# Forward transform of the long convolutions split by residues of the tokens, on two sets of four PSUM banks

### What does this kernel compute?

```python
def fft_long_conv(u, kf, d):
    L = u.shape[1]
    uf = jnp.fft.rfft(u, n=2 * L, axis=1)
    y = jnp.fft.irfft(uf * kf[None], n=2 * L, axis=1)[:, :L]
    return y + u * d.astype(jnp.float32)

def hyena(hy, conv_w, conv_b, kf, hy_bias):
    u = short_conv(hy, conv_w, conv_b).astype(jnp.float32)
    v, x1, x2 = jnp.split(u, HY_ORDER + 1, axis=-1)
    gates = (x1, x2)
    z = v
    for o in range(HY_ORDER):
        z = gates[o] * fft_long_conv(z, kf[:, o], hy_bias[o])
    return z.astype(hy.dtype)
...
mix = group_rms_norm(jnp.concatenate([attn, hyo], -1), mix_norm_g[l])
h = layer_norm(alpha * h + mix @ w_out[l], ln1_g[l], ln1_b[l])
ffn = peer(h, peer_wq[l], peer_subkeys[l], peer_u[l], peer_v[l])
h = layer_norm(alpha * h + ffn, ln2_g[l], ln2_b[l])
```

### Which lines change?

Tokens are sorted by their residue modulo 4, in the order 0, 2, 1, 3. The residues 0 and 2 of the even tokens are each transformed at 128 base frequencies alone (4 products for a block), and the sum and the difference of the two give the lower and the upper frequencies; the odd residues keep their 8 products. A forward step is now a whole block of 256 channels, in four banks, and the eight banks are two such sets. Per block ScalarE copies 1024 elements of a partition, GpSimd makes the sum and the difference (`fold_even`), and VectorE folds them with the odd part in four operations. A block of forward products has 12 products where two pieces had 16. The own rows get a table of their own, and the sets' new order moves the first products with W_out behind the second `mixing.back`. Copying, square and root of the first own rows come behind the last copy on ScalarE.

```diff
-                        positions = slice(t // 2 + 2 * P * (t % 2), 2 * P * (t % 2 + 1), 2)
+                        positions = slice(LongConvs.RESIDUES[t], T, TT)
                         mm = pe.transpose(conv_ps[:, t * P:(t + 1) * P], conv[:, i % RING, positions],
...
-    STEPS = [("piece", m) for m in range(6)] + [("back", 0), ("piece", 6), ("piece", 7), ("back", 1), ("piece", 8),
-                                                ("piece", 9), ("back", 2), ("piece", 10), ("piece", 11), ("back", 3)]
-    STEPS += [("piece", 12), ("own", 0), ("piece", 13), ("piece", 14), ("piece", 15)]
-    SETS = 4
-
-    READS = [("piece", m) for m in range(5)] + [("back", 0), ("piece", 5), ("piece", 6), ("piece", 7), ("back", 1),
-                                                ("piece", 8), ("piece", 9), ("back", 2), ("piece", 10), ("piece", 11),
-                                                ("back", 3)] + [("piece", m) for m in range(12, 16)]
-
-    def __init__(self, s, work, dft, idft, G, Y, acc, z_tok, x1_tok, dft_landed, g_landed):
+    BLOCKS = 2 * HY // UNIT
+
+    RESIDUES = (0, 2, 1, 3)
+
+    BACK_SETS = (4, 6, 0, 2)
+
+    PE_STEPS = [("forward", 0), ("forward", 1), ("forward", 2), ("back", 0), ("back", 1), ("forward", 3), ("forward", 4),
+                ("back", 2), ("back", 3), ("forward", 5), ("forward", 6), ("forward", 7)]
+
+    DVE_STEPS = [("multiply", 0), ("multiply", 1), ("multiply", 2), ("gate", 0), ("gate", 1), ("multiply", 3),
+                 ("multiply", 4), ("gate", 2), ("gate", 3), ("multiply", 5), ("multiply", 6)]
+
+    SETS = (0, 4, 0, 0, 4, 4, 0, 4)
+
...
-        pair = self.STEPS.index((kind, i)) % self.SETS
-        return self.acc[:, 2 * pair:2 * pair + 2, :].rearrange("p b (h c) -> p (b h) c", h=2)
+        if kind == "forward":
+            return self.acc[:, self.SETS[i]:self.SETS[i] + 4, :].rearrange("p b (a c) -> p b a c", a=2)
+        first = self.BACK_SETS[i]
+        return self.acc[:, first:first + 2, :].rearrange("p b (h c) -> p (b h) c", h=2)
     def load_spectrum(self, sp, spectra, m):
...
-
-        if step >= self.SETS:
-            kind, i = self.STEPS[step - self.SETS]
-            if kind == "piece":
-                pe.wait_ge(self.re_ready, i + 1)
-            else:
-                pe.wait_ge(self.gated, 4 * (i + 1))
-
-    def piece(self, pe, m):
-        c, j = self.PIECES[m % self.NP]
-        out = self.banks("piece", m)
-        if m == 0:
+    def banks_free(self, pe, kind, i):
+
+        if kind == "forward":
+            if i in (2, 3, 5, 7):
+                pe.wait_ge(self.re_ready, {2: 2, 3: 6, 5: 10, 7: 12}[i])
+            elif i in (4, 6):
+                pe.wait_ge(self.gated, {4: 4, 6: 8}[i])
+        elif i in (0, 2):
+            pe.wait_ge(self.re_ready, {0: 4, 2: 8}[i])
+
+    def forward(self, pe, i):
+        out = self.banks("forward", i)
+        c = i % (HY // UNIT)
+        if i == 0:
             pe.wait_ge(self.dft_landed, 16)
-        if m >= self.NP:
-
-            pe.wait_ge(self.gated, 4 * (c + 1))
-        for q in range(4):
-            par, part = q // 2, q % 2
-            for x in range(2):
-                mm = pe.matmul(out[:, q, :], self.dft[:, 2 * par + x, part * 2 * P + j * P:part * 2 * P + (j + 1) * P],
-                               self.z_tok[:, 2 * par + x, self.cols(c)], start=x == 0, stop=x == 1)
-        mm.then_inc(self.u_ready, 1)
+        if i >= HY // UNIT:
+
+            pe.wait_ge(self.gated, 2 * (c + 1))
+        for t in range(2):
+            for part in range(2):
+                mm = pe.matmul(out[:, t, part, :], self.dft[:, t, part * P:(part + 1) * P], self.z_tok[:, t, self.cols(c)],
+                               start=True, stop=True)
+        mm.then_inc(self.even_ready, 1)
+        for x in range(4):
+            for t in (2, 3):
+                mm = pe.matmul(out[:, 2 + x // 2, x % 2, :], self.dft[:, t, x * P:(x + 1) * P],
+                               self.z_tok[:, t, self.cols(c)], start=t == 2, stop=t == 3)
+        mm.then_inc(self.odd_ready, 1)
     def back(self, pe, c):
         out = self.banks("back", c)
         if c == 0:
-            pe.wait_ge(self.idft_landed, 16)
+            pe.wait_ge(self.idft_landed, 32)
         pe.wait_ge(self.y_ready, 2 * c + 2)
         for b in range(4):
             for f in range(4):
...
-    def keep_even(self, act, m):
-        act.wait_ge(self.u_ready, m + 1)
-        if m >= 2:
-            act.wait_ge(self.folded, m - 1)
-        act.activation(self.even[:, m % 2, :, :], self.banks("piece", m)[:, 0:2, :], ACT.Copy).then_inc(self.even_kept, 1)
-
-    def fold(self, dve, m):
-        even, out = self.even[:, m % 2], self.banks("piece", m)
-        plus, minus = out[:, 0:2, :], out[:, 2:4, :]
-        dve.wait_ge(self.even_kept, m + 1)
-        dve.tensor_tensor(plus, even, minus, ALU.add)
-        dve.tensor_tensor(minus, even, minus, ALU.subtract).then_inc(self.folded, 1)
+    def keep_even(self, act, i):
+        act.wait_ge(self.even_ready, i + 1)
+        if i >= 1:
+            act.wait_ge(self.halves_ready, i)
+        act.activation(self.even[:, :, :, :], self.banks("forward", i)[:, 0:2, :, :], ACT.Copy).then_inc(self.even_kept, 1)
+
+    def fold_even(self, pool, i):
+        pool.wait_ge(self.even_kept, i + 1)
+        if i >= 1:
+            pool.wait_ge(self.folded, i)
+        first, second = self.even[:, 0, :, :], self.even[:, 1, :, :]
+        pool.tensor_tensor(self.halves[:, 0, :, :], first, second, ALU.add)
+        pool.tensor_tensor(self.halves[:, 1, :, :], first, second, ALU.subtract).then_inc(self.halves_ready, 1)
+
+    def fold(self, dve, i):
+
+        b0, b1, b2, b3 = (self.banks("forward", i)[:, b, :, :] for b in range(4))
+        plus, minus = self.halves[:, 0, :, :], self.halves[:, 1, :, :]
+        dve.wait_ge(self.odd_ready, i + 1)
+        dve.wait_ge(self.halves_ready, i + 1)
+        dve.tensor_tensor(b0, plus, b2, ALU.add)
+        dve.tensor_tensor(b2, plus, b2, ALU.subtract)
+        dve.tensor_tensor(b1, minus, b3, ALU.add)
+        dve.tensor_tensor(b3, minus, b3, ALU.subtract).then_inc(self.folded, 1)
     def multiply(self, dve, m):
         G, prod, im_part = self.G[:, m % 4], self.prod[:, m % 4], self.im_part[:, m % 4]
-        F = self.banks("piece", m).rearrange("p (s a) c -> p a s c", a=2)
-        self.fold(dve, m)
-        dve.wait_ge(self.folded, m + 1)
+        i, j = m // 2, m % 2
+        F = self.banks("forward", i)[:, j:j + 3:2, :, :].rearrange("p s a c -> p a s c")
+        if j == 0:
+            self.fold(dve, i)
+            dve.wait_ge(self.folded, i + 1)
         dve.wait_ge(self.g_landed[m % 4], 16 * (m // 4 + 1))
         if m >= 4:
...
-        for b in range(4):
-
-            dve.wait_ge(self.convolved, 4 * c + 2 * (b // 2) + 2)
-            dve.tensor_tensor(self.z_tok[:, b, self.cols(c)], out[:, b, :], self.x1_tok[:, b, self.cols(c)], ALU.mult
+        for half in range(2):
+            at = slice(2 * half, 2 * half + 2)
+
+            dve.wait_ge(self.convolved, 4 * c + 2 * half + 2)
+            dve.tensor_tensor(self.z_tok[:, at, self.cols(c)], out[:, at, :], self.x1_tok[:, at, self.cols(c)], ALU.mult
                               ).then_inc(self.gated, 1)
     def combine(self, engine, m):
...
-        if c == 1:
-
-            pe.wait_ge(self.convs.re_ready, 2 * LongConvs.NP - 1)
+        if c == 0:
+            pe.wait_ge(self.convs.re_ready, 2 * LongConvs.NP - 2)
+        else:
+
+            pe.wait_ge(self.convs.re_ready, 2 * LongConvs.NP)
         pe.wait_ge(self.convs.y_ready, LongConvs.NP + 4 * c + 4)
         for par in range(2):
-            at = par * 2 * P + OWN_AT // 2
+            at = par * n
             for f in range(4):
-                mm = pe.matmul(self.acc[par * n:(par + 1) * n, self.BACK_BANKS[c], :], self.convs.idft[:, f, at:at + n],
+                mm = pe.matmul(self.acc[par * n:(par + 1) * n, self.BACK_BANKS[c], :], self.convs.own_idft[:, f, at:at + n],
                                self.convs.Y[:, 2 * c:2 * c + 2, f % 2, f // 2, par, :], start=f == 0, stop=f == 3)
         mm.then_inc(self.back_ready, 1)
     def keep(self, act, c):
         if c == 0:
-            act.wait_ge(self.convs.gated, 16)
+            act.wait_ge(self.convs.gated, 8)
         act.wait_ge(self.back_ready, c + 1)
         act.activation(self.z2[:, c, :], self.acc[0:OWN, self.BACK_BANKS[c], :], ACT.Copy).then_inc(self.kept, 1)
...
-        if k == 0:
-            pe.wait_ge(self.mix_ready, 1)
+        pe.wait_ge(self.mix_ready, 1)
...
-            for step, (kind, i) in enumerate(LongConvs.STEPS):
-                convs.bank_free(pe, step)
-                {"piece": convs.piece, "back": convs.back, "own": mixing.back}[kind](pe, i)
-                if (kind, i) == ("piece", 13):
-                    mixing.turn(pe, 0)
-                if (kind, i) == ("piece", 14):
-                    mixing.norm.sums(pe, mixing.sums(0), consts["ones"], 0)
-
```

(128 more changed lines are left out.)

1 line of the change is left out of this document (removed).

### Where does the old version spend its time?

How to read it: one execution, slowest core, us unless ns; L and a number is a source line. 1 busy time by engine, 2 the same in 40 slices (tenths; PEclk the granted TensorE clock), 3 DMA queues, 4 the chain that set the end, 5 groups by cost and what they waited for, 6 DMA issues and landing times.

```text
span 1012.6 us, 9558 instructions; the slowest of 8 cores (996.6 to 1012.6 us)
## 1 busy us (share of the span) xinstructions
PE 603.2 (60%) x2702; PEld 452.3 (45%) x2702; DVE 687.2 (68%) x960; ACT 275.2 (27%) x503; POOL 231.0 (23%) x181
## 2 busy tenths in 40 slices
PE   5888878999999999999998997600000000000004
PEld 3576767888777777778863642200000000000002
DVE  4789845455444556559764746897789778977866
ACT  1577624334433444420011332110011001100000
POOL 2356540000000000027541111141114110514410
PEclk9999989999999999999999997855555555555556
DMA  8636357654445436558344689999999999999994
GB/s 206 154 134 183 134 154 184 193 162 143 142 137 159 127 104 192 183 204 300 125 150 174 227 290 334 331 343 344 337 347 343 341 336 349 341 338 345 343 337 153
DMA packets 40968, 238.54 MB, mean 236 GB/s; under 512 B 5449, under 2 KB 10889, under 8 KB 28628
## 3 DMA queue, kind: packets, MB, share of 16 engines
q0 software_dynamic: 9968, 134.22, 38.6%
q1 hardware_dynamic: 30948, 103.70, 32.7%
HBM read 227.95 MB, written 9.96 MB: 235 GB/s over the span
## 4 chain that ended last, share of the span: by engine, by line
DMA 30%; PE 12%; DVE 8%; issue 5%; ACT 1%; DVEq 0%; POOLq 0%; ACTq 0%
DMA expert_pair_work<-peer_uv,picks 14%; DMA expert_pair_w_out<-peer_uv,picks 7%; DMA expert_pair_x<-peer_uv,picks 6%; DMA expert_pair_v<-peer_uv,picks 3%; DVE expert_sums L1942 3%; PE mixing_acc L1251 2%; PE mixing_acc L1262 2%; PE mixing_acc L1415 2%; PE mixing_acc L1625 1%; PE mixing_acc L1355 1%; DVE products L1290 1%; DVE imaginary_part L1288 1%; DVE mixing_acc L1276 1%; DVE mixing_acc L1277 1%; DVE mixing_acc L1289 1%
## 5 line engine op out<-in xcount | busy, mean ns | idle before, releaser
L244 PE MATMUL mixing_acc<-ones_sb 128*128 128x128 f32 x60 | 8.7, 299 | 327.6 <-DVE expert_sums L1942 327.6
L244 PEld LDWEIGHTS mixing_acc<-ones_sb 128*128 128x128 f32 x60 | 8.1, 210 | 328.6 <-issue 328.5
L889 PE MATMUL in_acc<-h0T_split,in_w_split 128*128 128x512 f32 (+1 forms) x320 | 122.2, 382 | 10.5 <-DVE in_w_split L146 6.9
L146 DVE TENSOR_TENSOR in_w_split<-raw_weights,in_w_split 128x1024 fp32r<-128x1024 f32 x86 | 101.6, 1221 | 37.5 <-ACT in_w_split L140 37.4
L890 PE MATMUL in_acc<-h0T_split,in_w_split 128*128 128x512 f32 (+1 forms) x320 | 121.9, 381 | 0.0
L891 PE MATMUL in_acc<-h0T_split,in_w_split 128*128 128x512 f32 (+1 forms) x320 | 121.9, 381 | 0.0
L140 ACT ACTIVATE in_w_split<-raw_weights 128x1024 fp32r<-128x1024 f32 x88 | 88.8, 1052 | 30.3 <-DMA raw_weights<-w_in 27.7
L1309 POOL TENSOR_TENSOR products<-products,imaginary_part 128x512 f32<-128x512 f32 x15 | 19.1, 1273 | 331.5 <-DVE products L1290 331.5
L1892 DVE SCALAR_TENSOR_TENSOR expert_pair_work<-expert_pair_work,h 128x2048 f32<-128x2048 f32 x27 | 61.8, 2290 | 37.0 <-DMA expert_pair_work<-peer_uv,picks 37.0
L1916 ACT ACTIVATE expert_weights<-expert_dots 128x1 f32<-128x1 f32 x60 | 12.2, 203 | 273.7 <-DVE expert_pair_work L1892 127.3
L889 PEld LDWEIGHTS in_acc<-h0T_split,in_w_split 128*128 128x128 f32 x320 | 62.2, 194 | 23.2 <-issue 12.6
(11 more groups left out here) (326 smaller groups left out, 1317.3 us busy)
## 6 DMA issues: line engine op xcount, KB each, us to landing
raw_weights<-w_in SPq DMA_DIRECT2D x88, 512.0 KB, 5.4
spectra<-spectrum_piece SPq DMA_DIRECT2D x16, 512.0 KB, 3.2
filter_spectrum<-spectra SPq DMA_DIRECT2D x16, 512.0 KB, 4.6
h<-x SPq DMA_DIRECT2D x4, 1024.0 KB, 13.2
w_out_rows<-w_out SPq DMA_DIRECT2D x4, 1024.0 KB, 7.8
wq_in_Y<-peer_wq SPq DMA_DIRECT2D x4, 1024.0 KB, 11.0
wq_in_w_out<-peer_wq SPq DMA_DIRECT2D x4, 1024.0 KB, 11.0
w_pairs<-f_w SPq DMA_DIRECT2D x8, 256.0 KB, 6.9
```

Of the source, the lines that this page charges most:

```text
L146: engine.tensor_tensor(self.part(i, 1), self.raw[:, i % RAW, :], self.part(i, 0).bitcast(F32), ALU.subtract).then_inc(self.lo_ready[i % 2], 1)
L889: pe.matmul(out, hi, xs[:, 0, k, 0:cols], start=k == 0, stop=False)
```

### How long did it take before?

| What | Value |
|---|---|
| Median of 3 runs | 1012.79 us |
| The profiled execution's own time | 1014.13 us |
| Its span (slowest core; the eight: 996.6 to 1012.6) | 1012.6 us |
| PE / DVE / ACT / POOL busy in the span | 60% / 68% / 27% / 23% |
| 436.8 to 472.0 us: PE / DVE / POOL busy | 34.86 / 27.63 / 19.88 us |
| 472.0 to 519.5 us: PE / DVE / POOL busy | 47.50 / 34.09 / 29.16 us |
| 519.5 to 540.3 us: PE / DVE / POOL busy | 17.84 / 19.12 / 7.72 us |
| ScalarE's copy of a piece's even half, 128x512 (line 1270) | 598 ns mean, x16 |
| Chain that ended last: DMA / PE / DVE / issue | 30% / 12% / 8% / 5% |

### Did it help?

The edit cost 1.3% of the run time.

The changed kernel is slower: median 1025.62 us (10 runs, 1022.99 to 1027.38) against 1011.81 us for the kernel before (10 runs, 1007.65 to 1033.66). The ratio is 1.0133, with a 95% interval of 1.0114 to 1.0152, or about 13.5 us. The profiled execution took 1024.85 us; its slowest core has a span of 1023.0 us.

The account below looks back on a forecast made before the run. VectorE was taken to pace the convolution stage first, TensorE from 471.9 to 519 us, then VectorE's last pieces and the own-rows and output products in line. Stage 5.7, clock 2 and tail 7.7 made 15 us more: 1028 us, range 1014 to 1037.

Parts of the forecast that it names:

- The terms for the convolution stage: Convolution stage up to the last combines: they end at 109 us against 103.5, 5.7 us later, plus 2 us of lower clock.
- the tail: After the second own-rows product: 46 instructions become 64 at 0.43 us each, 7.7 us more on the path to expert picks.
- the missing quarter: Forward products on TensorE in the convolution stage: 64 of 256 instructions fewer, worth at most 14 us.
- The sum: Whole kernel: 5.7 + 2 + 7.7 = 15 us more, with nothing absorbing it later, giving 1028 us.
- 2 us of lower clock: TensorE in the convolution stage: two or three idle stretches of 4 to 6 us may add 2 us.
- The gap of TensorE that it took as its model: TensorE's idle stretch ahead of the slow own-rows product at 540.3 us, likened to the forecast stretches of 4 to 6 us.
- The way to a faster kernel: GpSimd and block-wise waits stay hidden, the TensorE-bound stretch returns 14 us, less 7.7 of tail: 1006 us; faster 0.11.

### Why was the prediction right?

Forecast were 1028 us, with a range from 1014 to 1037, and 0.80 for slower. Measured: 1025.62 us and a ratio of 1.0133. The direction and the size held, and so did the main mechanism: the missing products gave nothing back, while GpSimd's work and the moved products with W_out came on the path. The terms for the convolution stage were wrong in their parts and right together, which is in part luck, and the tail was over-sized by 1.3 us, 7.7 against 6.4.

**The main cause.** Two things cost the time. First, the even residues' sum and difference were put on GpSimd, between TensorE and VectorE: with those two operations per block left out of the changed kernel it fell from a ratio of 1.0133 to 1.0075, about 5.9 us. Second, 16 instructions of products with W_out lost the idle TensorE time in which they ran: the kernel before with nothing but these moved behind the second own-rows product took 1019.02 us against 1011.78, ratio 1.0067, about 6.8 us. Together they are 0.0125 of the 0.0133.

**The products saved are off the path.** The prediction took at most 14 us for the missing quarter and credited none of it, since VectorE with 9.2 us per block, and GpSimd with 10.2, set the pace against 5.2 us of products. That held. With all 16 products put back and GpSimd's fold gone, the time from the stage's first product to the last one of the second own rows was 116.3 to 116.6 us on the cores that started the stage at full clock, against 117.2 to 117.5 us in the changed kernel. On the cores that started at the lower clock it was 119.4 against 118.9 to 119.8 us. The split by itself, without GpSimd's part, does shorten it: from 116.5 to 113.0 us in the median of the eight cores, by 2.6 to 6.6 us between cores that started alike. These 3.5 us only make up for the waiting for whole blocks, which costs as much: with 16 products but a start on the first piece of a block it was 112.9 us too.

**GpSimd's fold in the path.** Forecast were VectorE idle for about 5 us at blocks 3 and 5, "until block 3 is through GpSimd", and GpSimd late for block 7 and the last combines. The trace has 4.90 us at both blocks, and 1.3 us at block 7 and ahead of the last combine. But the reason given for the two long stretches was wrong for the most part: with the fold left out they are still 4.56 us, as VectorE waits for TensorE's last product of the block. And waits of 1.3 us at blocks 4 and 6 were not forecast. What GpSimd costs is 0.3 us at blocks 3 and 5, 1.5 us ahead of the first fold of the stage, and the waits at blocks 4, 6 and 7, where its eight operations per block, 10.2 us, take longer than VectorE's work on one. With the fold left out the first own-rows product also ran at full clock, 5.3 us where the changed kernel took 6.8 to 7.0 us on every core.

**The stage's length.** The sum had 5.7 us, with the last output spectrum at 109 us after the first product, and 2 us of lower clock: 7.7 us. The slowest cores give 9.0 us, but the slowest core before had started the stage at full clock and the slowest core after at the lower one, and that is no work of the change: four of the eight cores started so before, and five after. Between cores that started alike the second own rows end 7.3 to 7.6 us later (full clock) and 7.3 to 8.2 us later (lower clock), so the 7.7 us held as a whole. Its parts did not. The last output spectrum came 8.1 to 8.3 us later on cores that started at full clock, and not 5.7: the third of the four backward products took 1.8 to 2.7 us longer than before on every core, at the lower clock, and the wait at block 6 was missing in the forecast. Then the prediction lacked a path: not the output spectrum but the attention's products were the last thing that the second own-rows product waited for. They stand behind the first own rows and their norm, took 5.1 to 6.7 us where they had taken 3.6, and put the start another 0.9 us back on the cores that started at full clock. In return the second own-rows product ran at full clock, 5.3 us on every core where it had taken 7.0 in the kernel before. The prediction counted lower clock as an addition alone, and this return of 1.7 us brought its sum back to the measured one. The gap of TensorE that it took as its model for stretches of 4 to 6 us, the one ahead of that product in the kernel before, was 3.0 us long.

**The tail.** The sum had 18 more instructions at 0.43 us behind the second own-rows product, 7.7 us. It was over-sized by a miscount: before, 48 instructions stood there and not 46. The chain that was read leaves out two of them, which ran while VectorE and ScalarE worked on the own rows:

```profile
548.65 1.13 PE L1415 MATMUL mixing_acc<-w_out_rows,mix_twice 128*128 128x512 f32 x2
549.97 0.67 PE L182 MATMUL mixing_acc<-hyena_norm_squares,ones_sb 128*128 128x256 f32 x2 [0.19 <-ACT hyena_norm_squares L178]
```

So 16 were moved, 6.9 us at 0.43 us each. Measured: 28.68 us from the end of the second own-rows product to the end of the products where it was 22.24, so 6.4 us, on every core. The remaining 0.4 us are the gap of 0.2 us ahead of the norm's sums, which the moved products now fill, and 0.2 us less for the sums themselves on the chain (0.43 us where it was 0.67). What the prediction did not say is that the order is no free choice any more. With the order of before put back into the changed kernel it took 1024.48 us, ratio 1.0114 with an interval of 1.0074 to 1.0154: no gain that can be measured, as TensorE has work without a gap from the attention's products to the end of the second own-rows product, which came 6.9 us later for the 16 instructions ahead of it.

**The way to a faster kernel**, with everything hidden and the 14 us given back, did not come about; a stretch in which TensorE alone had set the pace, 47 us long, became one in which VectorE waits for TensorE's and GpSimd's latencies in turn.

What stays open: the four-bank sets and the new order of steps, apart from readiness and tail, are left with 1.0 us in the medians (112.9 against 111.9), 0.7 to 3.0 us between cores that started alike, and 0.0010 in the ratios, inside both intervals. The parts that the traces show, 7.3 to 8.2 us of stage and 6.4 us of tail, add up to 13.7 to 14.6 us between cores that started alike, and the ratio gives 13.5. Each kernel has one trace, so differences of less than about 1 us between them are not shown.

### What carries over to other kernels?

Before products are bought off with a further step, count the engines between TensorE and the next use of its banks. A step on a mostly idle engine costs where nothing else makes the next engine wait as long: here little behind the backward products (0.3 us of a stretch of 4.9), but 1.5 us at the start and 1.3 us wherever GpSimd's queue was behind. Leave the step out once to see which. Products on an engine that doesn't set the pace buy little. Signal readiness by the smallest part that the next engine can use; here a whole block instead of a piece cost about 3.5 us. If work ahead of the last dependent step comes later, look at what had been laid in that step's waiting time, since it comes out on the path, and count it in the timeline, as the chain can leave instructions out. And compare traces core by core among cores that began alike: here the state of the clock at the stage's start alone is worth 1.7 us.

### What did the runs show of the hardware that had not been expected?

Products removed made the others slower. Between blocks TensorE now stood idle for 4.7 to 4.9 us, and behind one such stretch the granted clock was 0.51 (the 1.2 GHz level) from 489.2 to 492.6 us and 0.99 after that. It was low also where no long gap stood directly before: from 536.5 us on TensorE did 2.1 us of work in 4.8 us, with gaps of about 1 us, and the attention's products ran at 0.50 from 541.3 us. An instruction of the four leading products of a block took 462 ns in the mean, where the same form took 380 ns before; all forward instructions together came to 49.6 us, and 192 at the old mean of 222 ns busy would have been 42.6 us, so 7 of the 14 us went this way. Of these 1.7 us are not the change's work: the core read after had taken 5.2 us for the stage's first 16 instructions and the core read before 3.5 us, and cores of both kinds are in either kernel.

That start differs between cores that do the same. Ahead of its first product each of two cores of the kernel before had 1.80 us of TensorE work in 3.8 us, with 1.15 us of idle time directly before it; one went on at a granted clock of 1.00, the other at 0.54. Four of the eight cores began in each way.
